# One gather of 16 KB rows per token, lookup sums on GpSimd, and sixteen tokens' sums in one bank

## Chip, cores and metric

The kernel runs on one core of one Trainium2 chip. The metric is device time in microseconds (us): the median of several executions, of which one more is profiled. The whole inference step is one launch.

## The reference

One layer of a decoder trunk for 320 tokens (256 of a prompt and 8 x 8 sampled), model width 2048, float32. After a first half (convolution, DeltaNet and attention branches, gated, merged and projected) comes the PEER feed-forward, on which the change bears:

```python
q = (xblk @ w_q).reshape(PEER_BLOCK, PEER_HEADS, 2, PEER_DK // 2)
t1, i1 = lax.top_k(s1, PEER_TOPK)
t2, i2 = lax.top_k(s2, PEER_TOPK)
cand = t1[..., :, None] + t2[..., None, :]
cidx = i1[..., :, None] * PEER_N_KEYS + i2[..., None, :]
top, pos = lax.top_k(cand, PEER_TOPK)
eidx = jnp.take_along_axis(cidx, pos, axis=-1)
gate = jax.nn.softmax(top, axis=-1)
act = jax.nn.gelu(jnp.einsum('td,thkd->thk', xblk, expert_u[eidx]))
return jnp.einsum('thk,thkd->td', gate * act, expert_v[eidx])
```

Each token takes 8 heads x 16 = 128 experts out of 16384. Of each it needs a row of `expert_u` (8 KB) for a dot product and a row of `expert_v` (8 KB) for a weighted sum: 2 MB per token. A residual add and a final norm follow.

## The kernel before

**Stages.** The tokens are two blocks, 128 (N0) and 192 (N1). The first half runs for all of them up to the branches; then merge, output projection and queries run for block 0 alone (`merge0`, `out0`, `pq0`), its top-k follows, and from then on the experts of tokens 0 to 127 are worked off one by one with one step of block 1's merge, output, queries and top-k beside each token (`second_block(s)`, s the token's number). The constants name the steps: merge to 60 (MERGE_END), output to 76, norm and transpositions to 84, queries from 84 (QUERY_AT), top-k from 89 to 121 (TOPK_AT, LISTS_AT). Tokens 128 to 319 have nothing beside them but the finishing of spans of output rows.

**One token.** Its 128 experts lie one per partition. GpSimd (POOL) issues an indirect DMA of 128 rows of `peer_u` (L2153) and one of `peer_v` (L2156), each into one of four slots. TensorE copies the hidden row to all partitions, from three bfloat16 parts per token, eight tokens' parts being 24 partitions of `hb` (`spread_token`, L1008). VectorE (DVE) multiplies and adds (`dot`, L2008, two halves), ScalarE (ACT) makes gelu and the weight (`weigh`, L1344 and L1346), and TensorE adds the 128 weighted v rows (L1025), eight matmuls of a token into one row of a bank. Eight tokens share a bank, banks 4 and 5 by turns; ACT copies a full bank out and issues four DMAs to `experts` in HBM (`store_group`, L1351 and L1354), after it has weighed the second token of the next eight.

**Who waits for whom.** TensorE's order for token r is: spread of r+1, the step of block 1, sum of r. The spread waits for the dot of the token before it (the four banks), the sum for the weight and the v rows. POOL's order is u(n+4), which waits for the dot of n (`dotted`), then v(n+4), which waits for the sum of n (`summed`). SP issues all weight tiles (1 MB each, 8 KB per partition) through a ring of five slots and the parts of the hidden rows through its own queue. In the merge steps a token takes one tile and every fourth two; ACT's tanh of the gates (`gate`, L1281) frees the bank of the next tile, and the last gate of a merge column is run at the first step of the next but one, behind the weighing of that token.

**Top-k** (`topk_part`) is DVE's, in four parts per head, 8 heads: parts 0 and 1 for the two score lists (L1856 to L1874, with the sum of candidates L1870), part 2 for the candidates, part 3 for the experts' numbers: a comparison with the positions (L1897), a product (L1902), a sum over 16 (L1904) and the joining of two digits (L1906). For block 0 all parts run in a row as TensorE delivers two score tiles per head (L548 for the queries, L870), ACT copying them (L1264). TensorE then waits (`pe.wait_ge(picked, PH)`, before L910), transposes the experts' numbers and goes on; POOL's first gather needs them.

```python
            for k in range(2):
                merge_tile(0, k)
            pe.wait_ge(picked, PH)
            nc.tensor.transpose(ps[2][:, 0:P], tk0["efull"][:, 0, :], ident[:]).then_inc(summed, SLOTS - 1)
            nc.tensor.transpose(ps[0][:, 0:P], tk0["efull"][:, 0, :], ident[:]).then_inc(lists_turned, 1)
            merge_tile(0, 2)
```

## Time and profile before

| | us |
|---|---|
| median of 3 runs | 3649.05 (3648.63 to 3650.09) |
| the profiled run | 3649.91, span 3648.2 |
| busy: TensorE, weight loads | 3092.8, 2062.8 |
| busy: DVE, ACT, POOL | 1793.6, 614.8, 793.4 |
| DMA, queue 0 (gathers) | 671.13 MB in 92160 packets |
| DMA, queue 1 (SP) | 401.87 MB in 104316 packets |

A busy time is the sum of an engine's instructions; a matmul's end is modelled. A DMA share is the time that packets took, over 16 engines and the stretch; it can pass 1 a little, as packets overlap. A row of the trace names line, engine, operation, output <- input, and, in brackets, the idle time ahead and what ended it.

### The profile page before, as it was taken

Reading aid. Unit: us, or ns where it says so; the run is one execution under the profiler, and the core shown is the slowest. Engines: PE = TensorE matmul, PEld = TensorE weight load, DVE = VectorE, ACT = ScalarE, POOL = GpSimd, SP = SyncE. Lnnn points to the kernel's source line nnn. Section 1 sums busy time; section 2 is a strip of 40 time slices with the busy share of each in tenths; the row PEclk is TensorE's granted clock in tenths of the full one; section 3 lists DMA queues with packets and bytes.
Section 4 is the critical chain, followed back from the end, with each engine's and each line's share of the span. In section 5 each row is a group of like instructions: output and inputs, shape, how many; then the busy total and the mean of one; then the engine's idle time right before and its main releaser. Section 6 shows DMA issues by size and latency. Waiting matters only on the chain.

```text
span 3648.2 us, 49711 instructions
## 1 busy us (share of the span) xinstructions
PE 3092.8 (85%) x17492; PEld 2062.8 (57%) x17492; DVE 1793.6 (49%) x4200; ACT 614.8 (17%) x1634; POOL 793.4 (22%) x891
## 2 busy tenths in 40 slices
PE   8989999999998999998999999798656666665565
PEld 7766777777776699998888887565100000000000
DVE  4496666665665200017333333469844444444444
ACT  1001222222222100011111011121211111111111
POOL 1000211111121000001222222223433333333332
PEclk9999999999999999999999999889755555555555
DMA  5343333333342688878999999999999999999998
GB/s 219 139 139 132 124 110 128 127 123 105 128 132 78 258 291 296 291 252 309 419 419 419 417 419 417 416 409 411 388 410 418 418 418 415 416 418 414 414 417 344
DMA packets 203590, 1096.10 MB, mean 300 GB/s; under 512 B 27420, under 2 KB 69276, under 8 KB 76076
## 3 DMA queue, kind: packets, MB, share of 16 engines
q0 software_dynamic: 92160, 671.13, 44.8%
q1 hardware_dynamic: 104316, 401.87, 30.8%
q10 hardware_dynamic: 7008, 21.67, 1.5%
q8 instruction: 69, 1.13, 0.1%
q14 instruction: 37, 0.30, 0.0%
HBM read 1062.88 MB, written 31.64 MB: 300 GB/s over the span
## 4 chain that ended last, share of the span: by engine, by line
PE 44%; DMA 27%; DVE 17%; issue 8%; POOL 2%; ACT 1%; DVEq 0%; ACTq 0%; POOLq 0%; SPq 0%
PE psum L548 27%; DMA branches<-in_peer_u,idx 23%; PE psum L639 7%; DMA ring<-in_peer_u,idx 4%; DVE branches L2008 2%; DVE branches L1510 2%; PE psum L1025 2%; DVE branches L1613 2%; DVE ring L2008 1%; PE psum L718 1%; PE psum L709 1%; PE psum L715 1%; DVE rs L1721 1%; POOL ring L2133 1%; PE psum L1008 1%
## 5 line engine op out<-in xcount | busy, mean ns | idle before, releaser
L2008 DVE CUSTOM_DVE_ANT_0 ring<-ring,psum 128x1024 f32<-128x1024 f32 x480 | 566.6, 1218 | 581.3 <-DMA ring<-in_peer_u,idx 507.9
L548 PE MATMUL psum<-hT,ring 128*128 128x128 f32 (+2 forms) x4768 | 793.6, 327 | 13.5 <-DMA ring<-in_w_glu 10.9
L548 PEld LDWEIGHTS psum<-hT,ring 128*128 128x128 f32 x4768 | 711.2, 194 | 88.1 <-issue 20.1
L1008 PE MATMUL psum<-shared,selb 24*128 24x512 bf16 x1280 | 303.5, 524 | 446.6 <-DVE dots L2008 445.4
L1008 PEld LDWEIGHTS psum<-shared,selb 24*128 24x128 bf16 x1280 | 56.1, 96 | 1017.1 <-DVE dots L2008 931.1
L639 PE MATMUL psum<-hT,ring 128*128 128x320 f32 x2112 | 622.9, 435 | 1.0 <-issue 1.0
L639 PEld LDWEIGHTS psum<-hT,ring 128*128 128x128 f32 x2112 | 380.0, 191 | 139.1 <-issue 17.6
L1344 ACT ACTIVATE ge<-dots 128x1 f32<-128x1 f32 x320 | 94.4, 295 | 1477.8 <-DVE dots L2008 1477.8
L2008 DVE CUSTOM_DVE_ANT_0 branches<-branches,psum 128x1024 f32<-128x1024 f32 x160 | 189.1, 1219 | 241.7 <-DMA branches<-in_peer_u,idx 205.1
L548 PE MATMUL psum<-branches,ring 128*128 128x128 f32 (+1 forms) x2048 | 295.4, 303 | 1.2 <-issue 1.2
L2153 POOL DMA_INDIRECT ring<-in_peer_u,idx x240 | 232.8, 970 | 284.7 <-DVE dots L2008 249.4
L548 PEld LDWEIGHTS psum<-branches,ring 128*128 128x128 f32 x2048 | 285.9, 192 | 4.7 <-issue 4.7
L548 PE MATMUL psum<-mm,ring 128*128 128x128 f32 (+2 forms) x1504 | 250.7, 328 | 1.2 <-DVE mm L1812 1.2
L548 PEld LDWEIGHTS psum<-mm,ring 128*128 128x128 f32 x1504 | 232.9, 192 | 17.5 <-issue 5.0
L1800 DVE SCALAR_TENSOR_TENSOR shared<-shared,psum 128x128 f32<-128x128 f32 (+1 forms) x96 | 28.0, 319 | 396.8 <-PE psum L548 396.8
L2127 POOL TENSOR_TENSOR mm<-mm,shared 128x256 f32<-128x256 f32 (+1 forms) x112 | 101.0, 935 | 244.7 <-DVE mm L1653 244.7
L1510 DVE SCALAR_TENSOR_TENSOR branches<-branches,dwp 128x256 f32<-128x256 f32 x464 | 137.9, 377 | 0.0
L1025 PE MATMUL psum<-branches,wz 128*8 128x512 f32 x640 | 126.4, 875 | 13.0 <-ACT wz L1346 8.4
L2156 POOL DMA_INDIRECT vmem<-in_peer_v,idx x80 | 75.1, 939 | 265.2 <-PE psum L1025 257.7
L1025 PE MATMUL psum<-vmem,wz 128*8 128x512 f32 x640 | 126.6, 877 | 5.5 <-ACT wz L1346 3.3
L1025 PE MATMUL psum<-kmem,wz 128*8 128x512 f32 x640 | 128.6, 890 | 2.6 <-ACT wz L1346 0.3
L1025 PE MATMUL psum<-mm,wz 128*8 128x512 f32 x640 | 127.5, 883 | 3.0 <-DMA mm<-in_peer_v,idx 0.8
(428 smaller groups left out, 2866.8 us busy)
## 6 DMA issues: line engine op xcount, KB each, us to landing
ring<-in_w_merge SPq DMA_DIRECT2D x160, 1024.0 KB, 6.1
ring<-in_w_head SPq DMA_DIRECT2D x64, 1024.0 KB, 5.7
ring<-in_w_outp SPq DMA_DIRECT2D x32, 1024.0 KB, 7.1
ring<-in_w_pq SPq DMA_DIRECT2D x32, 1024.0 KB, 8.9
ring<-in_w_att SPq DMA_DIRECT2D x24, 1024.0 KB, 6.1
ring<-in_w_mem SPq DMA_DIRECT2D x16, 1024.0 KB, 4.8
ring<-in_w_glu SPq DMA_DIRECT2D x16, 1024.0 KB, 6.0
out_qkv_out<-ring ACTq DMA_DIRECT2D x16, 520.5 KB
```

Source lines behind the costliest of these rows:

```text
L548: last = mat(out, ring[:, j, (k0 + kt) * P:(k0 + kt + 1) * P], src[:, kt, :], start=kt == 0, stop=kt == kts - 1)
L639: last = mat(ps[j][:, 0:TOKENS], ring[:, j, kt * P:(kt + 1) * P], hT[:, kt, :], start=kt == 0, stop=kt == KT - 1)
L709: last = mat(ps[4][:, u * P:(u + 1) * P], lt[:, l, u * P:(u + 1) * P], tn[:, u, :], start=True, stop=True)
L1008: last = mat(ps[q][:, :], selb[32 * q:32 * q + 24, j, :], hb[32 * q:32 * q + 24, g_, :], start=True, stop=True)
L1025: last = mat(psum[32 * q:32 * q + group, 4 + g_, :], wz[:, g_, r % group, :], v_slots[s][:, q * 512:(q + 1) * 512], start=r % group == 0, ...
L1344: fn(ge[:, g_, j:j + 1], dots[:, g_, j, 0:1], ACT.Gelu_apprx_tanh, bias=dots[:, g_, j, 1:2]).then_inc(ge_ready, 1)
L1510: st(v.scalar_tensor_tensor(acc_, src, w, acc_, ALU.mult, ALU.add))
L1613: st(v.reciprocal(nrm[:, :, :], nrm[:, :, :]))
L2008: v.tensor_tensor_reduce(out=u, in0=u, in1=x, scale=1.0, scalar=0.0, op0=ALU.mult, op1=ALU.add, accum_out=dots[:, g_, j, half_:half_ + 1]) ...
L2127: g.tensor_tensor(lt[:, l, 0:units * P].rearrange("p (u n) -> p u n", u=units), at3[:, 0:units, :], lm[:, l, :].unsqueeze(1).to_broadcast( ...
L2153: g.indirect_dma_start(u_slots[s], None, io["peer_u"], at_).then_inc(u_in[s], 16)
L2156: g.indirect_dma_start(v_slots[s], None, io["peer_v"], at_).then_inc(v_in[s], 16)
```

## The change

The two tables become one with 16 KB rows (u, then v), and a token's two gathers one, into one of four joint slots; for this `ring` and `mm`, and `kmem` and `vmem`, become one tensor each. The gather waits for the sum of the token four before. Sixteen tokens' sums go to sixteen rows of bank 4 and are stored at once, ahead of the first weighing of the next sixteen. The hidden rows' parts are loaded as 32 partitions (24 used). In the first 128 tokens POOL's loop is unrolled and takes the row numbers from `eT`, without a copy. For seven of eight heads of either top-k the product and the sum over 16 move from DVE to POOL (`lookup_sums`, five instructions: a product of 512 elements per partition for block 0 and 1024 for block 1, then sums of halves), and DVE joins the digits in part 1 of the next head; POOL does block 1's between two gathers (SUMS_AT). In TensorE's order the transposition of the experts' numbers moves into the middle of the second merge tile. Waits for `store` counts, the last eight tokens (still in bank 5) and unchanged neighbours are left out here.

```diff
--- before.py
+++ after.py
-        ring = sb("ring", [P, 8, D])
+        ring_mm = sb("ring_mm", [P, 8 * D + KT * TOKENS])
...
-        u_slots = [ring[:, 5, :], ring[:, 6, :], ring[:, 7, :], b0[:, 0:D]]
-        v_slots = [b0[:, D:2 * D], mmf[:, 0:D], kflat, vflat]
+        uv_slots = [ring_mm[:, 5 * D:7 * D], b0, ring_mm[:, 7 * D:9 * D], kv[:, :]]
+        u_slots, v_slots = [x[:, 0:D] for x in uv_slots], [x[:, D:] for x in uv_slots]
...
-        wz = sb("wz", [P, 2, 8, 8])
+        wz = sb("wz", [P, 16, 16])
...
-        hparts = nc.dram_tensor("hparts", (UT, 3, D), BF16, kind="Internal").ap()
+        PAD = 8
+        hrows = nc.dram_tensor("hrows", (PAD + 3 * UT, D), BF16, kind="Internal").ap()
+        hparts = hrows[PAD:, :].rearrange("(t m) d -> t m d", m=3)
...
+        SUMS_AT = {PART_AT[4 * h + 3] + TOPK_AT + SLOTS: h for h in range(PH - 1)}
...
-                rows_ = hparts[bass.ds(16 * i + 8 * g_, group)].rearrange("t m d -> (t m) d")
+                rows_ = hrows[bass.ds(48 * i + 24 * g_, 32)]
                 for q in range(4):
-                    sp.dma_start(hb[32 * q:32 * q + 24, g_, :], rows_[:, q * 512:(q + 1) * 512]).then_inc(hb_in[g_], 16)
+                    sp.dma_start(hb[32 * q:32 * q + 32, g_, :], rows_[:, q * 512:(q + 1) * 512]).then_inc(hb_in[g_], 16)
...
-            for k in range(2):
-                merge_tile(0, k)
+            merge_tile(0, 0)
+            arrived("merge1", 1, 0)
+            pe.wait_ge(merge_read[2], KT)
+            for kt in range(KT // 2):
+                mat(regions[1], ring[:, 1, kt * P:(kt + 1) * P], h1_[:, kt, :], start=kt == 0, stop=False)
             pe.wait_ge(picked, PH)
             nc.tensor.transpose(ps[2][:, 0:P], tk0["efull"][:, 0, :], ident[:]).then_inc(summed, SLOTS - 1)
             nc.tensor.transpose(ps[0][:, 0:P], tk0["efull"][:, 0, :], ident[:]).then_inc(lists_turned, 1)
+            for kt in range(KT // 2, KT):
+                last = mat(regions[1], ring[:, 1, kt * P:(kt + 1) * P], h1_[:, kt, :], start=False, stop=kt == KT - 1)
+            last.then_inc(tiles_done, 1)
...
-                        last = mat(ps[q][:, :], selb[32 * q:32 * q + 24, j, :], hb[32 * q:32 * q + 24, g_, :], start=True, stop=True)
+                        last = mat(ps[q][:, :], selb[32 * q:32 * q + 32, j, :], hb[32 * q:32 * q + 32, g_, :], start=True, stop=True)
...
-                    pe.wait_ge(v_in[s], 64 * i + 16 * (r // 4) + 16)
-                    if r % group == 0:
-                        pe.wait_ge(acc_read[g_], i)
+                    pe.wait_ge(uv_in[s], 64 * i + 16 * (r // 4) + 16)
+                    if r == 0:
+                        pe.wait_ge(acc_read[0], i)
                     for q in range(4):
...
+                            last = mat(psum[32 * q:32 * q + 2 * group, 4, :], wz[:, r, :], v_row,
+                                       start=r == 0, stop=r == 2 * group - 1, skip_group_check=True)
...
-            def store_group(i, g_):
-                act.wait_ge(summed, 16 * i + group * (g_ + 1) + SLOTS)
-                act.wait_ge(experts_out[g_], 64 * i)
-                fn(osb[:, g_, :], ps[4 + g_], ACT.Copy).then_inc(acc_read[g_], 1)
-                act.wait_ge(acc_read[g_], i + 1)
+            def store_tokens(i, n):
+                act.wait_ge(summed, 16 * i + n + SLOTS)
+                act.wait_ge(experts_out[0], 64 * i)
+                fn(osb[:, 0, :], ps[4], ACT.Copy).then_inc(acc_read[0], 1)
+                act.wait_ge(acc_read[0], i + 1)
                 for q in range(4):
-                    act.dma_start(experts[bass.ds(16 * i + 8 * g_, group), q * 512:(q + 1) * 512], osb[32 * q:32 * q + group, g_, :])\
-                        .then_inc(experts_out[g_], 16)
+                    act.dma_start(experts[bass.ds(16 * i, n), q * 512:(q + 1) * 512], osb[32 * q:32 * q + n, 0, :])\
+                        .then_inc(experts_out[0], 16)
...
                     act.wait_ge(g8_ready, 2 * i + g_ + 1)
+                    if not g_ and not first:
+                        store_tokens(i - 1, 2 * group)
                     for j in range(group):
                         weigh(i, group * g_ + j)
-                        if j == 1:
-                            if g_:
-                                store_group(i, 0)
-                            elif not first:
-                                store_group(i - 1, 1)
+                        if final and g_ and j == 1:
+                            store_tokens(i, group)
...
+                    if h:
+                        dve.wait_ge(um_ready, H + summed_heads(tk, h))
+                        join_digits(tk, h - 1)
...
+                    same = v.tensor_tensor(eq, fdig.rearrange("p x n -> p (x n)").unsqueeze(2).to_broadcast([P, 2 * units * TOPK, TOPK]),
+                                           iota16[:].unsqueeze(1).to_broadcast([P, 2 * units * TOPK, TOPK]), ALU.is_equal)
+                    if h < PH - 1:
+                        same.then_inc(at_ready, 1)
+                    else:
...
-                dve.wait_ge(u_in[s], 64 * i + 16 * (r // 4) + 16)
+                dve.wait_ge(uv_in[s], 64 * i + 16 * (r // 4) + 16)
...
+            def lookup_sums(tk, h):
+
+                eq = tk["eq"]
+                e4 = eq.rearrange("p (x k) r -> p x k r", x=2 * tk["units"])
+                i4 = tk["i16"].rearrange("p x t k -> p (x t) k").unsqueeze(2).to_broadcast([P, 2 * tk["units"], TOPK, TOPK])
+                pool.wait_ge(at_ready, H + summed_heads(tk, h) + 1)
+                st(g.tensor_tensor(e4, e4, i4, ALU.mult))
+                for w in (8, 4, 2):
+                    st.wait()
+                    st(g.tensor_tensor(eq[:, :, 0:w], eq[:, :, 0:w], eq[:, :, w:2 * w], ALU.add))
+                st.wait()
+                g.tensor_tensor(tk["e12"].rearrange("p x n -> p (x n)"), eq[:, :, 0], eq[:, :, 1], ALU.add).then_inc(um_ready, 1)
...
+            lookup_sums(tk0, 0)
+            pool.wait_ge(part_taken, 3)
+            pool.wait_ge(rest_ready, 1)
+            g.tensor_tensor(hres0, hres0, parts[:, 1, :], ALU.subtract).then_inc(rest_ready, 1)
...
-                        pool.wait_ge(dotted[1], n + 1)
-                        g.indirect_dma_start(u_slots[s], None, io["peer_u"], at_).then_inc(u_in[s], 16)
                         pool.wait_ge(lists_ready, 1)
                         pool.wait_ge(summed, n + 1)
-                        g.indirect_dma_start(v_slots[s], None, io["peer_v"], at_).then_inc(v_in[s], 16)
+                        g.indirect_dma_start(uv_slots[s], None, io["peer_uv"], at_).then_inc(uv_in[s], 16)
+                        if beside and n in SUMS_AT:
+                            lookup_sums(tk1, SUMS_AT[n])
...
-    arr["peer_u"] = a["peer_u"][0]
-    arr["peer_v"] = a["peer_v"][0]
+    arr["peer_uv"] = np.concatenate([a["peer_u"][0], a["peer_v"][0]], 1)
```

## Rows read from the trace of the kernel before

**Rows 1.** Busy shares of the DMA engines in 40 slices of the span, from the page.

```profile
DMA  5343333333342688878999999999999999999998
```

**Rows 2.** Table of stretches: us; busy PE, PEld, DVE, ACT, POOL; PEclk, DMA, GB/s.

```profile
1736.20:2056.20 320.00, 320.00 (x2082) 267.58 (x2081) 110.93 (x209) 35.68 (x117) 76.24 (x85) 1.00 1.01 419
...
2500.00:2649.00 149.00, 103.89 (x568) 48.88 (x564) 132.09 (x404) 30.11 (x93) 56.27 (x59) 0.77 0.98 395
...
2757.90:3310.50 552.60, 335.58 (x1298) 35.66 (x1296) 256.07 (x432) 90.89 (x258) 205.73 (x229) 0.50 1.01 417
```

**Rows 3.** Waits of VectorE between 2760 and 3260 us: us in total, times, longest.

```profile
DVE ring L2008 <- DMA ring<-in_peer_u,idx: 199.4, 74, 3.3
```

**Rows 4.** Table of stretches for line L1346, once per token: busy us, PEclk, DMA, GB/s.

```profile
1736.00:2221.50 485.50, 17.69 (x60) 1.00 1.01 418
...
2649.00:3310.00 661.00, 37.39 (x127) 0.50 1.01 416
```

**Rows 5.** DMA queues in 2760:3260, in 16.5:22.8 and in 2382.5:2387.6 (the last two).

```profile
q0 software_dynamic: 28356, 206.51, 100.1%
...
q1 hardware_dynamic: 175, 2.81, 104.8%
...
q10 hardware_dynamic: 111, 1.36, 62.6%
q0 software_dynamic: 97, 0.67, 35.0%
```

**Rows 6.** Timeline of one token, 2940 to 2947 us: start, us, instruction.

```profile
2940.05 1.22 DVE L2008 CUSTOM_DVE_ANT_0 ring<-ring,psum 128x1024 f32<-128x1024 f32 x1 [3.25 <-DMA ring<-in_peer_u,idx]
...
2946.04 0.94 POOL L2156 DMA_INDIRECT branches<-in_peer_v,idx  x1 [1.91 <-PE psum L1025]
```

**Rows 7.** DVE and POOL around the first top-k: chain of waits, then timeline and lines.

```profile
1656.14 0.61 DVE vmem L1859 x3
...
1664.29 0.61 DVE vmem L1859 x3
...
1647.84 2.80 DVE L1870 TENSOR_TENSOR vmem<-vmem 128x256 f32<-128x256 f32 x1
...
1646.27 4.09 POOL L2140 TENSOR_TENSOR mm<-mm 128x2048 f32<-128x2048 f32 x1 [10.42 <-ACT mm L1241]
...
L1904 DVE TENSOR_REDUCE vmem<-vmem 128x32 f32<-128x512 bf16 x8 | 5.5, 686 | 0.3
...
L1902 DVE TENSOR_TENSOR vmem<-vmem 128x512 bf16<-128x512 bf16 x8 | 3.4, 424 | 0.3
```

**Rows 8.** Timeline of TensorE, 1678 to 1725 us.

```profile
1678.09 3.74 PE L548 MATMUL psum<-hT,ring 128*128 128x128 f32 x32
...
1681.89 3.74 PE L548 MATMUL psum<-hT,ring 128*128 128x128 f32 x32
...
1704.74 0.45 PE L910 MATMUL psum<-ident,vmem 128*128 128x128 f32 x1 [7.21 <-DVE vmem L1906]
...
1705.19 7.88 PE L548 MATMUL psum<-branches,ring 128*128 128x192 f32 x32
...
1724.48 0.40 PE L1008 MATMUL psum<-shared,selb 24*128 24x512 bf16 x4
```

**Rows 9.** The chain of waits in stage A: start, us, what.

```profile
1751.33 10.60 PE psum L548 x64
1761.93 0.97 PE psum L1025 x8
...
1783.33 10.60 PE psum L548 x64
```

**Rows 10.** Timeline of ScalarE in stage A: one store of sums.

```profile
1862.31 0.58 ACT L1351 ACTIVATE shared<-psum 128x512 f32<-128x512 f32 x1
1862.92 1.32 ACTq L1354 DMA_DIRECT2D experts<-shared  x4
```

**Rows 11.** Timeline of the end, 3639 us: the last token's sum.

```profile
3639.34 1.90 PE L1025 MATMUL psum<-vmem,wz 128*8 128x512 f32 x8 [3.03 <-ACT wz L1346]
```

More of the change, by code:

```diff
@@ L195, in build @@
         zs = view(seven, at, TOKENS)
-        mmf = mm[:, :, :].rearrange("p a b -> p (a b)")
+        mmf = ring_mm[:, 8 * D:]
         at = [0]
@@ L331, in build @@
         hb_in, hb_before = (qst_in, qwin_out), 16 * H
-        u_in, v_in = ([sem(f"{n}{s}") for s in range(4)] for n in ("u_in", "v_in"))
+        uv_in = [sem(f"uv_in{s}") for s in range(4)]
         in_memq, MEM_PARTS = (in_mem, w_in[4], w_in[5]), ((0, 4), (4, 10), (10, 16))
         SLOTS = 4
+        SUMS_AT = {PART_AT[4 * h + 3] + TOPK_AT + SLOTS: h for h in range(PH - 1)}
         part_taken = sem("part_taken")
@@ L346, in build, with summed_heads @@
         regions = [ps[6][:, 0:N1], ps[7][:, 0:N1]]
+        def summed_heads(tk, h):
+            return h + (0 if tk is tk0 else PH - 1)
         def tile_step(n):
@@ L516, in _ @@
                         token_parts(PAIRS - 1, g_)
-                for g_ in two:
-                    sp.wait_ge(experts_out[g_], 64 * (8 * (t + 1) if t < 2 else PAIRS - g_))
+                sp.wait_ge(experts_out[0], 64 * (8 * (t + 1) if t < 2 else PAIRS))
                 sp.wait_ge(in_late, 32 + 16 * t)
@@ L2135, in _ @@
                 st.leave(H)
-            for m in two:
-                pool.wait_ge(part_taken, m + 2)
-                if m:
-                    pool.wait_ge(rest_ready, m)
-                g.tensor_tensor(hres0, hres0, parts[:, m, :], ALU.subtract).then_inc(rest_ready, 1)
-            def gather_pair(i):
+            def lookup_sums(tk, h):
[5 more added lines that the diff above has]
+                for w in (8, 4, 2):
+                    st.wait()
+                    st(g.tensor_tensor(eq[:, :, 0:w], eq[:, :, 0:w], eq[:, :, w:2 * w], ALU.add))
+                st.wait()
+                g.tensor_tensor(tk["e12"].rearrange("p x n -> p (x n)"), eq[:, :, 0], eq[:, :, 1], ALU.add).then_inc(um_ready, 1)
@@ L2143, in gather_pair @@
+            pool.wait_ge(part_taken, 2)
+            g.tensor_tensor(hres0, hres0, parts[:, 0, :], ALU.subtract).then_inc(rest_ready, 1)
+            lookup_sums(tk0, 0)
+            pool.wait_ge(part_taken, 3)
+            pool.wait_ge(rest_ready, 1)
+            g.tensor_tensor(hres0, hres0, parts[:, 1, :], ALU.subtract).then_inc(rest_ready, 1)
+            def gather_pair(i, beside=False):
                 for g_ in two:
-                    g.tensor_copy(idx8[:, g_, :], eT[:, bass.ds(16 * i + 8 * g_, group)]).then_inc(idx_ready, 1)
@@ L2145, in gather_pair @@
-                    pool.wait_ge(idx_ready, 2 * i + g_ + 1)
+                    if not beside:
+                        g.tensor_copy(idx8[:, g_, :], eT[:, bass.ds(16 * i + 8 * g_, group)]).then_inc(idx_ready, 1)
+                        pool.wait_ge(idx_ready, 2 * i + g_ - 15)
                     for j in range(group):
                         s, n = j % 4, 16 * i + group * g_ + j
-                        at_ = bass.IndirectOffsetOnAxis(ap=idx8[:, g_, j:j + 1], axis=0)
-                        pool.to_reg(n + 1)
-                        pool.wait_ge(lists_ready, 1)
-                        pool.wait_ge(dotted[1], n + 1)
-                        g.indirect_dma_start(u_slots[s], None, io["peer_u"], at_).then_inc(u_in[s], 16)
+                        at_ = bass.IndirectOffsetOnAxis(ap=eT[:, n:n + 1] if beside else idx8[:, g_, j:j + 1], axis=0)
+                        if not beside:
+                            pool.to_reg(n + 1)
@@ L2154, in gather_pair @@
                         pool.wait_ge(lists_ready, 1)
                         pool.wait_ge(summed, n + 1)
-                        g.indirect_dma_start(v_slots[s], None, io["peer_v"], at_).then_inc(v_in[s], 16)
+                        g.indirect_dma_start(uv_slots[s], None, io["peer_uv"], at_).then_inc(uv_in[s], 16)
+                        if beside and n in SUMS_AT:
+                            lookup_sums(tk1, SUMS_AT[n])
+            for h in range(1, PH - 1):
+                lookup_sums(tk0, h)
@@ L2158, in _ @@
             pool.wait_ge(stored, 32)
             pool.wait_ge(lists_ready, 1)
-            with pool.Fori(0, 8) as i:
-                gather_pair(i)
+            for i in range(8):
+                gather_pair(i, beside=True)
             pool.wait_ge(lists_ready, 3)
```

57 lines of the change are left out of this document (31 added, 26 removed).

## The prediction

> **What bounds the kernel now.** I read the slices of the page first, then one table of stretches, then the waits of the engine that reads the gathered rows. From about 1710 us to the end the sixteen DMA engines are busy in every slice [rows 1]; before it they are not, and there TensorE sets the pace. So the second half is the one to price, in three stages [rows 2]. Stage A (tokens 0 to 60, beside the second block's merge) has DMA at 1.01 and TensorE busy for all 320 us of the first stretch: both are at their limit. Stage B (tokens 60 to 128) has DMA nearly full, and its end has DVE at 132.1 of 149 us. Stage C (tokens 128 to 320) has gathers alone: DMA 1.01, DVE and TensorE half idle. What DVE waits for there is the DMA of the u rows, nothing else [rows 3]. Per token: A took 485.5 us for 60 tokens, 8.09 us; C took 661 us for 127, 5.20 us, with the two interruptions by finished spans inside [rows 4]. The profiled span is 3648.2 us, its run 3649.9; the median of the runs is 3649.05, so I subtract from 3649.
>
> **Fewer, larger packets.** In C queue 0 moved 206.51 MB in 500 us with a share of 100.1%, that is 8008 engine-us for 201670 KiB: 39.7 ns per KiB, 318 ns for each 8 KB row with its part of the completion packets (28356 packets, of which some 25200 are rows). No row of before gathers 16 KB. The nearest rows are a load of 20 KB lines from HBM and a store of 12 KB lines, both while the engines were full: 104.8% of 6.3 us for 2.81 MB is 38.5 ns per KiB, and 62.6% of 5.1 us for 1.36 MB is 38.5 too [rows 5]. At that price a 16 KB row takes 616 ns against 635 for two of 8 KB. Part of these 19 ns is an overlap: the shares in C add up to a little over 100%, so a packet's recorded time covers about 4 ns of its neighbour's, and there are half as many neighbours. That leaves 15 ns per row. Each engine carries 8 such rows per token: 0.12 us per token. One completion packet less per engine, and sums stored by 16 engines with half the packets on the busiest, are counted in that. Bounds: 0.01 us per token if the cost goes by bytes alone, 0.20 if the stores' engines are the slow ones and all 19 ns and the store packets are saved. I take 0.12, since two rows of larger packets agree. Over 320 tokens: **-38 us** (range -3 to -64). Whether it is all gained depends on DMA staying full.
>
> **The joint slot.** Now u(n+4) is issued after the dot of n and v(n+4) after its sum; then both go after the sum. In C a dot starts at 2940.05, when its row has landed, and POOL starts the issue that its token's sum releases at 2946.04, for 0.94 [rows 6]: 6.9 us from landing to the end of the next issue, some 8 with its start. Four slots at 5 us are 20 us, so over two gathers stay queued: no cost. In A the spreads, sums (0.97) and tiles (10.60 for two) of two tokens can lie between dot and sum [rows 9], 18 us of a cycle of 32; 14 us are left for a gather: still no cost by itself. POOL issues one gather per token, not two.
>
> **Top-k of the first block.** Heads 1 to 7 no longer do L1902 and L1904 on DVE: 0.42 + 0.69 us and their gaps, 1.2 us of a head's 8.15 (head starts at 1656.14 and 1664.29 [rows 7]), so 6.95. But TensorE gives a head's two score tiles every 2 x 3.80 = 7.6 us (1678.09, 1681.89 [rows 8]), so DVE becomes paced by it: head 7 starts near 1689.4 and ends near 1697.6, where the transposition of the experts' numbers now waits until 1704.74. **-7 us**. POOL's sums are 512+256+128+64+32 elements; at 4.09 us for 2048 [rows 7] that is 2.0 us and five starts, under the 3.3 us until the next head's L1870. There a row warns: L1870 took 2.80 us for 256 elements, where L1902 takes 0.42 for 512, while POOL's L2140 ran [rows 7]. The Trainium skill (SBUF — State Buffer, Who interferes with whom) says that a DVE instruction with two SBUF inputs and a GpSimd one that reads SBUF shut each other out; the row agrees. One such block is expected at most and the spare 0.6 us per head absorbs it; a block of 2.4 us in each of seven heads would cost 17 us and turn -7 into +10. From that point TensorE does the same work as before (half a merge tile moved behind the transposition), so the first spread, now at 1724.48 [rows 8], moves by the same 7.
>
> **Stage A.** TensorE alone needs 32.0 us for four tokens (1751.33 to 1783.33 [rows 9]), 8.0 each; it lost 5 us to late gathers in 60 tokens. Here the change adds a wait: ACT now takes the sums of tokens 0 to 15 at once, and must wait for the last of them before it weighs token 16. Behind that wait stand the copy 0.58, four DMA issues 1.32 [rows 10], the weighing 0.6, and the gate of the previous merge column, for which the next tile's bank waits: about 2.9 us of TensorE idle, three times (tokens 16, 32, 48), and the tile after a gap can run at the lower clock: 7.88 us for 5.4 after a gap of 7.2 [rows 8]. Together 9 to 15 us. The gathers do not wait meanwhile: up to three tokens' rows can be ahead (15 us of DMA work), and B, which is limited by DMA, takes them back. I charge **+5 us** for DMA idle (0 to 15). In B and C the same wait costs nothing: in C the sum is over before 2946.04 [rows 6], copy and issues take 1.9, and the next token is weighed only 5.1 us after the last; in B no tile waits for a gate.
>
> **Second top-k.** L1902 and L1904 go for seven heads: with two token columns and twice the elements of rows 7, so up to 2.2 us per head, 0.5 us per token where DVE is the limit (some 12 tokens). That is 6 us, but DMA has only 2% of idle there to give back [rows 2]: **-3 us**. POOL sums 1984 elements, 4 us, between two gathers that are over 5 us apart; hidden. If not, seven times up to 4 us.
>
> **Tail.** Before, the last u rows land 2.5 us before the last v rows and the last sum starts at 3639.34 [rows 11] just behind them. Now dot 2.4 and weighing 0.7 stand behind the joint landing: **+2 us**. Parts in 32 partitions instead of 24: two 1 KB rows per engine and DMA as before on the busiest engines, the other four join; matmuls as long. Zero, 0.02 us per token either way.
>
> **Sum:** -38 -7 +5 -3 +2 = -41; 3649 - 41 = **3608 us**.
>
> **Rivals.** (1) Forecast: 3608, own range 3590 to 3625. (2) The gather's time goes by bytes, or its rows still travel as 8 KB packets, so the change doesn't do what it says: -3 in place of -38; the gates' waits of A are then behind DMA, +3. 3649 -3 -7 +3 -3 +2 = 3641. For it: 8 KB rows of the gather and of tiles take the same time wherever DMA is full. Against: both larger packets in rows 5. (3) The upper bound: -64 for the rows and no idle, 3649 -64 -7 -3 +2 = 3577. It needs the stores' engines to be the slowest, which no row shows. (4) Slower: tiles starve in A. Where queue 10's 12 KB packets met the gather's 8 KB ones, 1.36 MB passed beside 0.67 [rows 5]: the queues seem to take turns packet by packet, so the larger one gets more. With 16 KB rows a tile of 8 packets per engine takes 8 x (0.616 + 0.314) = 7.4 us and a token needs 1.25 tiles: 9.3 us in place of 8.09, +72 over 60 tokens, and 260 x 0.12 = -31 elsewhere: 3649 +72 -31 -7 +2 = 3685. It decides if a gather is pending all the time. Against it: only one gather is asked for per token and takes 7.4 of 8 us, then tiles have all of the engines; no byte is lost. The Trainium skill (DMA: Bandwidth & Descriptors, Queues, rings and completion order) states this turn-taking at packet boundaries; the row agrees.
>
> **Numbers.** Chances: (1) 0.62, (2) 0.18, (3) 0.12, (4) 0.08. A measurement here can tell 0.2%, 7.3 us. (2) lies on that edge, half of it counts as no change: faster 0.83, same 0.09, slower 0.08. The range of 8 in 10 takes in (1), most of (2) and the near part of (3): 3582 to 3641.
>
> **What would show it.** Right: in C queue 0 with half the packets at about 620 ns, 421 to 428 GB/s, a gather every 4.98 us; the transposition of the experts' numbers near 1698; TensorE gaps at tokens 16, 32 and 48. Wrong: packets of 8192 bytes, a pace still at 5.1, L1870 long in every head, or tile waits of TensorE in A.

## The result, and the profile after

The kernel after takes 3636.45 us (median of 6 runs, 3631.66 to 3638.86), beside 3650.61 us for the kernel before (3648.63 to 3653.07, 6 runs). The ratio is 0.996, with a 95% interval of 0.995 to 0.997: 14.2 us faster, 0.4%. The forecast was 3608, 41 us faster. The sign was right and the time lies in the range, but the gain is a third of what was forecast. The profiled run took 3638.8, its span is 3636.2 (before 3648.2).

The first view is the table of stretches, the same three as in [rows 2].

```profile
1736.20:2056.20 320.00, 313.00 (x2014) 262.16 (x2012) 106.82 (x202) 34.01 (x112) 35.59 (x38) 0.99 1.00 413
2500.00:2649.00 149.00, 107.36 (x568) 49.64 (x560) 121.98 (x387) 28.73 (x90) 49.80 (x53) 0.75 0.96 393
2757.90:3310.50 552.60, 342.52 (x1320) 39.16 (x1320) 260.78 (x440) 89.89 (x255) 106.03 (x124) 0.50 1.01 423
```

In stage C the engines now move 423 GB/s for 417. In stage A it is 413 for 419, and TensorE, which before had no idle time there, has 7 us of it. At B's end VectorE works 10 us less, and the DMA share fell from 0.98 to 0.96: DMA did not fill the time that VectorE saved.

The queues of the 500 us that [rows 5] shows (packets, MB, share of 16 engines), and VectorE's waits in them, beside [rows 3]:

```profile
q0 software_dynamic: 14352, 208.97, 99.3%
q1 hardware_dynamic: 2380, 1.64, 1.1%
q10 hardware_dynamic: 768, 0.79, 0.4%
```

```profile
DVE ring_mm L2036 <- DMA ring_mm<-in_peer_uv,idx: 134.0, 50, 3.8
DVE branches L2036 <- DMA branches<-in_peer_uv,idx: 68.7, 25, 3.1
DVE kv L2036 <- DMA kv<-in_peer_uv,idx: 63.1, 25, 2.5
```

Half the packets, so the rows do travel whole: rival 2 is out in its form "the change doesn't do what it says". 99.3% of 500 x 16 us over 208.97 MB (204072 KiB) is 38.9 ns per KiB, 623 ns for a 16 KB row, where two of 8 KB took 635. The forecast had 616. VectorE still waits for rows in C and for nothing else.

TensorE between the first block's top-k and the first spread, beside [rows 8]:

```profile
1699.35 0.30 PE L919 MATMUL psum<-ident,kv 128*128 128x128 f32 x1 [3.42 <-DVE kv L1860]
...
1702.20 5.36 PE L554 MATMUL psum<-branches,ring_mm 128*128 128x192 f32 x32
...
1718.97 0.40 PE L1020 MATMUL psum<-shared,selb 32*128 32x512 bf16 x4
```

The transposition is at 1699.35 (before 1704.74) and the first spread at 1718.97 (before 1724.48): 5.4 and 5.5 us earlier, forecast 7. The addition of the candidates, L1870 before, is L1893 now (first the group by form, 1640 to 1700 us, instructions and mean ns, then the starts of heads 1 to 3 on VectorE, L1879, and what lies between them):

```profile
L1893 DVE TENSOR_TENSOR kv<-kv 128x256 f32<-128x256 f32 x8 | 7.0, 881 | 0.0
```

```profile
1645.50 0.49 DVE L1879 MAX8 kv<-kv 128x8 f32<-128x128 f32 x2 [0.72 <-ACT kv L1282]
...
1647.89 4.08 POOL L2182 TENSOR_TENSOR ring_mm<-ring_mm 128x2048 f32<-128x2048 f32 x1
...
1648.26 3.99 DVE L1893 TENSOR_TENSOR kv<-kv 128x256 f32<-128x256 f32 x1
...
1655.85 0.48 DVE L1879 MAX8 kv<-kv 128x8 f32<-128x128 f32 x2
...
1658.60 0.45 DVE L1893 TENSOR_TENSOR kv<-kv 128x256 f32<-128x256 f32 x1
...
1662.84 0.48 DVE L1879 MAX8 kv<-kv 128x8 f32<-128x128 f32 x2
```

The mean of 881 ns hides one long instruction. Of the eight, seven take 0.41 to 0.45 us (0.40 before), so the lookup sums on POOL cost VectorE next to nothing; the eighth takes 3.99. It ends just behind L2182, the subtraction of 2048 elements that is L2140 in the kernel before, as the one of 2.80 us does there [rows 7]. The first head's lookup sums now stand ahead of that subtraction, so it starts later and covers more of the addition. The Trainium skill (SBUF — State Buffer, Who interferes with whom) has GpSimd and a two-input DVE instruction exclude each other; these rows agree. Heads 2 to 7 start 6.98 us apart, where they were 8.15 apart: the 1.2 us per head came in full. The forecast's pace of 7.6 from TensorE's tiles did not bind, since TensorE was ahead by then. Seven heads save 8.2 us; the longer addition takes 1.2 of it, head 1's wait for its scores 0.7, and the first head begins 1.0 us later in this trace (1637.9 for 1636.9).

Now the boundary of two sixteens in stage A, token 16, first on TensorE and then on ScalarE (start, us, instruction, idle before and what ended it):

```profile
1847.06 5.36 PE L554 MATMUL psum<-branches,ring_mm 128*128 128x192 f32 x32
1852.35 1.05 PE L1042 MATMUL psum<-kv,wz 128*16 128x512 f32 x8
1853.34 0.40 PE L1020 MATMUL psum<-shared,selb 32*128 32x512 bf16 x4
1857.22 6.96 PE L554 MATMUL psum<-hT,ring_mm 128*128 128x192 f32 x31 [3.49 <-ACT shared L1299]
```

```profile
1853.52 0.60 ACT L1369 ACTIVATE shared<-psum 128x512 f32<-128x512 f32 x1 [14.99 <-PE psum L1042]
1854.15 2.04 ACTq L1372 DMA_DIRECT2D experts<-shared  x4
1856.24 0.29 ACT L1362 ACTIVATE ge<-dots 128x1 f32<-128x1 f32 x1 [2.12 <-issue]
1856.57 0.29 ACT L1364 ACTIVATE wz<-ge,g 128x1 f32<-128x1 f32 x1
1856.77 0.31 ACT L1299 ACTIVATE shared<-psum 128x192 f32<-128x192 f32 x1
```

ScalarE stands 15 us before the sum of token 15, then copies, issues four DMAs (2.04 us, where [rows 10] had 1.32), weighs token 16 and only then takes the gate that TensorE's next tile waits for. TensorE idles 3.49 us, and 31 of the 32 matmuls of its next tile take 6.96 us, where a whole tile elsewhere takes about 5.4. The chain is the one that the forecast named. The same gap stands at tokens 32 and 48 (3.51 and 3.37 us).

To see where time goes over the whole second half, the start of each token's dot in the trace after, minus that of the same token before, worked out from the two timelines (us; before's start in brackets):

```
token    0 (1725.3)  16 (1847.5)  20 (1879.5)  44 (2079.5)  60 (2206.3)  76 (2333.6)  128 (2645.9)  208 (3062.7)  319 (3636.3)
after     -5.5        -5.5         -0.3         -2.9         +3.5         -4.4          +3.2         -2.8         -11.2
```

By stage (first dot; 0 to 60; 60 to 128; 128 to 319; from there to the end), the forecast's terms beside what the two spans show:

```
            first dot   A: 0-60   B: 60-128   C: 128-319   end     sum
before      1725.3      481.0     439.6       990.4        11.9    3648.2
after       1719.8      490.0     439.2       976.1        11.1    3636.2
difference  -5.5        +9.0      -0.4        -14.3        -0.8    -12.0
forecast    -7          -2.2      -11.2       -23          +2      -41
```

(A: 60 x -0.12 + 5; B: 68 x -0.12 - 3; C: 192 x -0.12.) No stage failed alone: A is off by 11 us, B by 11, C by 9. Where a boundary of stages falls also moves with how many rows lie ready in slots there, so one of these lengths by itself is good to a few us: two of the runs below, store_later and sum_first, differ only from token 76 on, and A took 479.8 and 483.3 us in their traces, with first dots 4.2 us apart. What a part is worth is read from the medians.

### The profile page after: what moved, and what is told of

Read it like the earlier page. It is cut to its first block, busy times and chain, and to the rows that moved or that the text cites. A ratio compares the mean times of both kernels' runs of the same rounds, so it can differ in the third digit from the quotient of the medians.

```text
span 3636.2 us, 48697 instructions
## 1 busy us (share of the span) xinstructions
PE 3095.8 (85%) x17492; PEld 2070.5 (57%) x17492; DVE 1774.4 (49%) x4172; ACT 607.7 (17%) x1615; POOL 532.9 (15%) x625
## 4 chain that ended last, share of the span: by engine, by line
PE 50%; DMA 22%; DVE 15%; issue 8%; POOL 2%; ACT 2%; DVEq 0%; ACTq 0%; POOLq 0%; SPq 0%
PE psum L554 30%; DMA kv<-in_peer_uv,idx 19%; PE psum L645 7%; PE psum L1042 5%; DVE branches L1527 2%; DVE kv L2036 2%; DVE branches L1630 2%; PE psum L724 1%; PE psum L715 1%; PE psum L721 1%; DMA branches<-in_peer_uv,shared 1%; DVE rs L1738 1%; DMA kv<-in_peer_uv,shared 1%; PE psum L1020 1%; POOL ring_mm L2161 1%
## 5 line engine op out<-in xcount | busy, mean ns | idle before, releaser
L554 PE MATMUL psum<-hT,ring_mm 128*128 128x128 f32 (+2 forms) x4736 | 793.0, 328 | 23.2 <-ACT shared L1299 10.4
L554 PEld LDWEIGHTS psum<-hT,ring_mm 128*128 128x128 f32 x4736 | 710.5, 195 | 98.2 <-issue 31.6
L1020 PE MATMUL psum<-shared,selb 32*128 32x512 bf16 x1280 | 299.6, 524 | 415.9 <-DVE dots L2036 415.6
L645 PE MATMUL psum<-hT,ring_mm 128*128 128x320 f32 x2112 | 623.7, 435 | 1.0 <-issue 1.0
L2036 DVE CUSTOM_DVE_ANT_0 ring_mm<-ring_mm,psum 128x1024 f32<-128x1024 f32 x320 | 377.9, 1218 | 377.0 <-DMA ring_mm<-in_peer_uv,idx 247.7
L645 PEld LDWEIGHTS psum<-hT,ring_mm 128*128 128x128 f32 x2112 | 380.2, 191 | 139.4 <-issue 17.9
L554 PE MATMUL psum<-branches,ring_mm 128*128 128x128 f32 (+1 forms) x2048 | 292.8, 301 | 1.2 <-issue 1.2
L554 PEld LDWEIGHTS psum<-branches,ring_mm 128*128 128x128 f32 x2048 | 283.4, 191 | 4.7 <-issue 4.7
L1042 PE MATMUL psum<-ring_mm,wz 128*16 128x512 f32 x1216 | 240.4, 875 | 27.8 <-ACT wz L1364 21.8
L554 PE MATMUL psum<-ring_mm 128*128 128x128 f32 (+2 forms) x1504 | 250.7, 328 | 5.1 <-DMA ring_mm<-in_w_outp 3.9
L554 PEld LDWEIGHTS psum<-ring_mm 128*128 128x128 f32 x1504 | 232.9, 192 | 21.7 <-DMA ring_mm<-in_w_outp 5.1
```

What stands on the lines that cost most here:

```text
L554: last = mat(out, ring[:, j, (k0 + kt) * P:(k0 + kt + 1) * P], src[:, kt, :], start=kt == 0, stop=kt == kts - 1)
L645: last = mat(ps[j][:, 0:TOKENS], ring[:, j, kt * P:(kt + 1) * P], hT[:, kt, :], start=kt == 0, stop=kt == KT - 1)
L1020: last = mat(ps[q][:, :], selb[32 * q:32 * q + 32, j, :], hb[32 * q:32 * q + 32, g_, :], start=True, stop=True)
L1042: last = mat(psum[32 * q:32 * q + 2 * group, 4, :], wz[:, r, :], v_row, start=r == 0, stop=r == 2 * group - 1, skip_group_check=True)
L2036: v.tensor_tensor_reduce(out=u, in0=u, in1=x, scale=1.0, scalar=0.0, op0=ALU.mult, op1=ALU.add, accum_out=dots[:, g_, j, half_:half_ + 1]) ...
```

## The experiments

They were timed in three groups beside the kernel before, whose medians were 3650.5, 3650.6 and 3649.8 us; each gain is taken from the median of its own group. An interval on one gain is 3 to 5 us to either side, in small_rows 7. The theory that they test: the rows' gain is real but smaller than forecast, and only C can give it out freely; in A the new wait takes more than the gain; in B something other than DMA is late. Its rivals are that the joint slot costs time, and that POOL's sums hold the gathers up.

**store_later.** The store of the finished sixteen goes behind the first token's weighing and its step of the second block.

```
-                    if not g_ and not first:
-                        store_tokens(i - 1, 2 * group)
                     for j in range(group):
                         weigh(i, group * g_ + j)
...
                             second_block(16 * i + group * g_ + j)
+                        if not g_ and not j and not first:
+                            store_tokens(i - 1, 2 * group)
```

> The kernel after, with the store of the previous sixteen sums moved behind the first token's weighing and its step of the second block, in all pairs. Theory 1 (the three waits at tokens 16, 32 and 48 cost what the sum starts show, 5.25 us each, and DMA has the room to use them): token 60 comes 12 to 16 us earlier than in the kernel after, and the end 10 to 16 us earlier, 3620 to 3627. Theory 2 (A is held by DMA anyway, or the lead is taken back in B): the gaps go, but the end moves by under 4 us, 3632 to 3638.

Measured 3627.97 us (5 runs, 3624.17 to 3630.81), ratio 0.9934 (0.992 to 0.9947): 8.5 us under the kernel after. TensorE at token 16:

```profile
1854.51 1.05 PE L1042 MATMUL psum<-kv,wz 128*16 128x512 f32 x8
1855.49 0.40 PE L1020 MATMUL psum<-shared,selb 32*128 32x512 bf16 x4
1855.82 5.47 PE L554 MATMUL psum<-hT,ring_mm 128*128 128x192 f32 x32
```

No gap and a tile at 5.47 us. A took 479.8 us, 10.2 less than after, and the end came 7.3 us earlier in the span. The lost 10 us were the wait, as theory 1 had it, but the end gives back somewhat less than theory 1's 10 to 16; 3628 lies just past the upper end of its 3620 to 3627.

**rows_only** and **joint_slot_only.** The kernel before with one 16 KB gather per token into joint slots (first diff); and with its two tables and 8 KB rows, but u asked for after the sum as well (second). The first leaves sums in eights, parts in 24 partitions and lookups as they were.

```
-                        pool.wait_ge(dotted[1], n + 1)
-                        g.indirect_dma_start(u_slots[s], None, io["peer_u"], at_).then_inc(u_in[s], 16)
-                        pool.wait_ge(lists_ready, 1)
                         pool.wait_ge(summed, n + 1)
-                        g.indirect_dma_start(v_slots[s], None, io["peer_v"], at_).then_inc(v_in[s], 16)
+                        g.indirect_dma_start(uv_slots[s], None, io["peer_uv"], at_).then_inc(uv_in[s], 16)
```

```
-                        pool.wait_ge(dotted[1], n + 1)
+                        pool.wait_ge(summed, n + 1)
                         g.indirect_dma_start(u_slots[s], None, io["peer_u"], at_).then_inc(u_in[s], 16)
-                        pool.wait_ge(lists_ready, 1)
-                        pool.wait_ge(summed, n + 1)
                         g.indirect_dma_start(v_slots[s], None, io["peer_v"], at_).then_inc(v_in[s], 16)
```

> The kernel before, with one gather of 16 KB rows into joint slots and nothing else of the change. Theory 1 (the row's gain is 0.075 us per token and comes only where DMA sets the pace): 192 tokens of stage C give 13 to 16 us, A loses its late gathers' 5 us, B gives 0 to 3: 3630 to 3637. Theory 2 (the joint slot costs in A and B what the rows gain there): C gains 14 but A or B gets 3 to 8 us longer, 3638 to 3644. Theory 3 (the sums of sixteen bring the gain in C): within 5 us of before.

> The kernel before, two tables and 8 KB rows as they are, but the next u row is asked for only after the sum, with the v row. Theory 1 (joint slots are free, the row size is what counts): within 3 us of before. Theory 2 (asking late costs where tiles or top-k parts lie between dot and sum): 4 to 12 us slower, all of it before token 128, and C at its 5.10 us per token.

Measured: rows_only 3646.16 (11 runs, ratio 0.9988, 0.9979 to 0.9997), 4.3 us faster; joint_slot_only 3656.44 (11 runs, ratio 1.0015, 1.0006 to 1.0024), 6.0 us slower. The joint slot is not free, as theory 2 of both has it: of the 6.0 us, A shows 2.7 and B 2.2. By its time alone rows_only fits theory 3 (within 5 us of before) and lies above theory 2's 3638 to 3644; but C is 9.6 us shorter with sums still in eights, which theory 3 denies, and B 4.3 longer, as theory 2 says. The rows gave less than theories 1 and 2 had. The two runs differ in packet size (and in gathers per token) alone: 10.3 us. C took 980.8 us in rows_only, 990.4 in joint_slot_only as before. The queue of the gathers in rows_only, 2760 to 3260 us:

```profile
q0 software_dynamic: 14306, 208.36, 99.4%
```

That is 39.1 ns per KiB, 625 ns per row, 10 less than two small ones. Between the dots of tokens 160 and 240 a token takes 5.105 us before and 5.051 with large rows: 0.054 us, 6.8 ns for each of the 8 rows of an engine. The other 3 ns of the 10 may be overlap of records, of which the forecast took off 4; no run measures it. The forecast had 19 less 4.

The joint slot's price shows in VectorE's waits between 1725 and 2230 us, before and in joint_slot_only (us in total, times, longest):

```profile
DVE ring L2008 <- DMA ring<-in_peer_u,idx: 68.0, 19, 6.8
...
DVE branches L2008 <- DMA branches<-in_peer_u,idx: 40.7, 8, 6.2
```

```profile
DVE ring L2008 <- DMA ring<-in_peer_u,idx: 107.1, 26, 7.8
DVE branches L2008 <- DMA branches<-in_peer_u,idx: 54.3, 10, 7.4
```

109 us of waits for rows became 161, and A took 483.7 us for 481.0. 52 us of added waits made A only 2.7 us longer: most of them lie behind other work.

**second_on_vector.** The kernel after with the second block's lookup sums back on VectorE.

```
-                        if beside and n in SUMS_AT:
-                            lookup_sums(tk1, SUMS_AT[n])
...
-                    if h < PH - 1:
+                    if h < PH - 1 and tk is tk0:
                         same.then_inc(at_ready, 1)
```

> The kernel after, with the second block's lookup sums back on VectorE. Theory 1 (they are worth nothing in B, since neither VectorE's time nor POOL's sets its pace): within 3 us of the kernel after, 3633 to 3640. Theory 2 (POOL's sums hold gathers up in B): 3 to 8 us faster, B shorter by as much. Theory 3 (VectorE's saved 1 to 2 us per head count): 4 to 12 us slower.

Measured 3637.7 us (5 runs, 3636.35 to 3639.7), ratio 0.9964 (0.9951 to 0.9978), 1.3 us from the kernel after: theory 1. The sums are worth nothing in B and cost nothing there. POOL's sums do stand between gathers, but the rival that they hold B up falls.

**sixteen_sums_only.** The kernel before with sixteen sums in one bank and one store for them, placed as in store_later.

```
-wz = sb("wz", [P, 2, 8, 8])
+wz = sb("wz", [P, 16, 16])
...
+                            last = mat(psum[32 * q:32 * q + 2 * group, 4, :], wz[:, r, :], v_row,
+                                       start=r == 0, stop=r == 2 * group - 1, skip_group_check=True)
...
+                        if not g_ and not j and not first:
+                            store_tokens(i - 1, 2 * group)
```

> The kernel before, with the sums of sixteen tokens in one bank and one store of 16 partitions for them (placed behind the first token's step of the second block, as in the run store_later), and nothing else. The rows alone took stage C from 5.105 to 5.051 us per token, the whole change to 5.019. Theory 1 (the other 0.032 us per token are the stores, which take half the packets on the busiest engines): C at 5.07 and the end 5 to 8 us earlier than before. Theory 2 (they are the parts in 32 partitions): C at 5.10 and the end within 3 us of before.

Measured 3642.64 us (11 runs, ratio 0.9978, 0.9969 to 0.9987), 8.0 us faster. C's pace is 5.084 us per token, 0.022 under before, and C 3.7 us shorter. So the sums and their stores bring 4 us in C, a little less than theory 1's pace, while the end gains the 8 of its upper bound; A and B are shorter by 0.9 and 2.9 in its trace. Which of them does it, the stores' packets or the one bank, this run does not tell. With the store in the right place, this part is worth nearly twice the rows' net (4.3 us).

**first_lookup_only.** The kernel before with the first block's lookup sums on POOL and the transposition moved up (the hunks of the change, with `if h < PH - 1 and tk is tk0`).

> The kernel before, with the lookup sums of the first block's top-k on POOL and the transposition moved up, as in the change, and nothing else. Theory 1 (a start earlier by 5.6 us is kept, since from there on the two kernels do the same work at DMA's pace): first dot 5 to 6 us earlier and the end 4 to 6 us earlier. Theory 2 (A is bound by TensorE, B by VectorE's chain: still kept). Theory 3 (the lead is lost, because the weights' tiles or the rest of the second block come no sooner): within 2 us of before.

Measured 3646.16 us (11 runs, ratio 0.9988, 0.9979 to 0.9997), 4.4 us faster. The first dot came 5.6 us earlier, the dot of token 60 only 1.3: A took 485.3 us for 481.0. At token 76 the lead is 3.6 us again, and so it is at the end. Theories 1 and 2 named the size; that A gives part of it back, neither did.

**rows_and_first_lookup.** Both of these together, on the kernel before.

> The kernel before, with the 16 KB rows in joint slots and the lookup sums of the first block on POOL, sums in eights and parts in 24 partitions as before. Each alone measured -4.3 and -4.4 us. Theory 1 (they help each other: with rows of 8 KB DMA can't follow the earlier start, and A took 485.3 instead of 481.0 us; with rows of 16 KB it can, as in store_later): 60 tokens of A in 479 to 481 us and the end 11 to 15 us earlier than before, 3636 to 3640. Theory 2 (they only add up): 3641 to 3643.

Measured 3638.55 us (8 runs, 3635.4 to 3643.62; ratio 0.9971, 0.9961 to 0.9982), 11.3 us faster, A 478.7 us. The median lies in theory 1's range, but it is only 2.6 us more than the two parts added up (8.7), less than the interval on any of the three, so theory 2 is not out. For theory 1 speak the lengths of A after an earlier start: 485.3, 485.6 and 485.8 us in the traces with small rows (here and below), 478.0 to 483.3 in those with large ones and no wait at tokens 16, 32 and 48. TensorE needs 32.0 us for four tokens [rows 9], 480 for 60, and no run came more than 2 us under that. That DMA and TensorE limit A together is the reading that fits; it is not shown further.

**small_rows.** The run store_later with the row size alone undone: two gathers of 8 KB from two tables into the joint slot, in all tokens.

```
-                        g.indirect_dma_start(uv_slots[s], None, io["peer_uv"], at_).then_inc(uv_in[s], 16)
+                        g.indirect_dma_start(u_slots[s], None, io["peer_u"], at_).then_inc(uv_in[s], 16)
+                        g.indirect_dma_start(v_slots[s], None, io["peer_v"], at_).then_inc(uv_in[s], 16)
```

> The run store_later (3628 us), with every token's rows gathered as two of 8 KB from two tables into the joint slots: the row size alone is undone. Theory 1 (large rows give 0.055 us per token in C, 10 us, and 4 to 6 us in A, where they let it run at TensorE's 8.0 us per token): 3640 to 3645, C near 5.08 us per token. Theory 2 (they give C's share alone): 3636 to 3639. Theory 3 (my forecast's 0.12 us per token): 3655 or more.

Measured 3651.26 us (12 runs, 3649.61 to 3654.9 but for one of 3691.58, which is in the ratio: 1.0014, 0.9996 to 1.0032): 23.3 us over store_later, between theories 1 and 3. C took 985.9 us for 974.9 (11.0), A 485.6 for 479.8 (5.8), tokens 76 to 128 320.8 for 315.0 (5.8). So theory 1 was right for C and A, and missed a gain in B. But the run undoes more than the row size: POOL, which adds up block 1's lookups between gathers, now issues two gathers per token. VectorE's waits for these sums between 2340 and 2640 us, here and in store_later:

```profile
DVE branches L1860 <- POOL branches L2175: 13.1, 6, 2.6
```

```profile
DVE branches L1860 <- POOL branches L2175: 2.0, 2, 1.4
```

That is 11 us more of waiting in the engine that is busiest there, so part of B's 5.8 us can be POOL's second issue and not the packets. How much, no run tells. The cleaner price of the row size is the 10.3 us between rows_only and joint_slot_only, where POOL has no sums.

**small_rows_to_76.** The same for tokens 0 to 75 alone; 16 KB rows from token 76.

```
+                        if beside and n < SMALL:
+                            g.indirect_dma_start(u_slots[s], None, io["peer_u"], at_).then_inc(uv_in[s], 16)
+                            g.indirect_dma_start(v_slots[s], None, io["peer_v"], at_).then_inc(uv_in[s], 16)
+                        else:
+                            g.indirect_dma_start(uv_slots[s], None, io["peer_uv"], at_).then_inc(uv_in[s], 16)
```

> The run store_later, with the rows of tokens 0 to 75 gathered as two of 8 KB from two tables into the same joint slots; 16 KB rows from token 76 on. Theory 1 (TensorE's waits for tiles in A and near token 70 come from the size of the row packets, beside which a tile's packets of 8 KB get fewer turns): a tile lands 9.6 us after its issue again, not 17 to 23, the waits of TensorE for tiles in stretch 1725 to 2360 (16 us in store_later) go, and token 76 comes as early as in store_later or up to 5 us earlier, since the larger rows gained nothing there. Theory 2 (they come from the joint slot or the bunched gathers): tiles still land after 17 us and the waits stay. Theory 3 (the larger rows do gain 0.05 us per token in A): token 76 comes 3 to 4 us later.

Measured 3630.56 us (5 runs, 3630.21 to 3633.19), ratio 0.9948 (0.9934 to 0.9962). It asks about the fourth rival. The DMA issues between 1750 and 2040 us (KB each, median us to landing) in store_later, then in this run:

```profile
ring_mm<-in_w_merge SPq DMA_DIRECT2D x45, 1024.0 KB, 17.0
```

```profile
ring_mm<-in_w_merge SPq DMA_DIRECT2D x45, 1024.0 KB, 9.7
```

And the same between 2226 and 2310 us, again store_later first:

```profile
ring_mm<-in_w_outp SPq DMA_DIRECT2D x10, 1024.0 KB, 23.4
```

```profile
ring_mm<-in_w_outp SPq DMA_DIRECT2D x11, 1024.0 KB, 9.7
```

Beside large rows a weight tile takes 17 and 23 us to land, beside small ones 9.7 (9.6 in the kernel before). The other pair says the same: in the first window it is 17.3 in rows_only and 9.6 in joint_slot_only. So the size of the row packets does it, not the joint slot. (In the kernel after, with TensorE's three gaps, it is 11.7 and 19.2.) The tiles that are loaded ahead cover nearly all of it. Once they don't; TensorE in store_later near token 70:

```profile
2283.52 0.40 PE L1020 MATMUL psum<-shared,selb 32*128 32x512 bf16 x4
2291.18 8.43 PE L554 MATMUL psum<-ring_mm 128*128 128x192 f32 x32 [7.26 <-DMA ring_mm<-in_w_outp]
```

With small rows that wait is gone, but A is 6 us longer (485.8 for 479.8) and token 76 comes 4.5 us later than in store_later: theory 1 for the waits, theory 3 for the time. By token 121 that lag is gone, and the end is 2.6 us later in the medians. Against small_rows, which differs from token 76 on, the end is some 21 us earlier: nearly all that small_rows loses, it loses there. The Trainium skill (DMA: Bandwidth & Descriptors, Queues, rings and completion order) lets an engine change queues only at packet boundaries; the landing times agree, and the price is small.

**sum_first.** store_later with the sum ahead of the step of the second block for tokens 76 to 127, but for tokens with a query tile.

```
+                    sum_first = beside and 16 * i + r >= OUT_END and 16 * i + r not in QUERIES
-                    if beside:
+                    if beside and not sum_first:
                         second_block(16 * i + r)
...
                     last.then_inc(summed, 1)
+                    if sum_first:
+                        second_block(16 * i + r)
```

> The run store_later, with TensorE taking a token's sum ahead of its step of the second block for tokens 76 to 127, but for the tokens with a query tile. Theory 1 (in B the joint slot is refilled too late, because the sum stands behind the scores and the turning of the lists: at token 121 the sum came 9 us after the dot, and the dot of token 125 waited for its row): token 128 comes 2 to 5 us earlier than in store_later, and so does the end, 3623 to 3626. Theory 2 (B is paced by VectorE's chain and the refill costs nothing): within 1.5 us of store_later, 3628. Theory 3 (the scores come later and the top-k waits for them): slower than store_later.

Measured 3627.62 us (5 runs, 3621.98 to 3628.56), ratio 0.9937 (0.9923 to 0.9951): as store_later, theory 2. Token 121's sum came 3.1 us after its dot, not 7.2 as in store_later, and still VectorE waited for rows a few tokens later:

```profile
2619.87 1.22 DVE L2039 CUSTOM_DVE_ANT_0 branches<-branches,psum 128x1024 f32<-128x1024 f32 x1 [2.04 <-DMA branches<-in_peer_uv,shared]
...
2626.24 1.22 DVE L2039 CUSTOM_DVE_ANT_0 ring_mm<-ring_mm,psum 128x1024 f32<-128x1024 f32 x1 [4.01 <-DMA ring_mm<-in_peer_uv,shared]
```

When the top-k ends, three dots come 2.8 to 4.4 us apart, closer than the 5.0 us at which C gets its rows, and the wait comes in both orders.

**parts_24.** store_later with the rows' parts in 24 partitions as before.

```
-                rows_ = hrows[bass.ds(48 * i + 24 * g_, 32)]
+                rows_ = hparts[bass.ds(16 * i + 8 * g_, group)].rearrange("t m d -> (t m) d")
...
-                    sp.dma_start(hb[32 * q:32 * q + 32, g_, :], rows_[:, q * 512:(q + 1) * 512]).then_inc(hb_in[g_], 16)
+                    sp.dma_start(hb[32 * q:32 * q + 24, g_, :], rows_[:, q * 512:(q + 1) * 512]).then_inc(hb_in[g_], 16)
```

> The run store_later, with the rows' parts in 24 partitions as before. Theory 1 (the 32 partitions are worth nothing, as the forecast said): within 2 us of store_later, C at 5.02 us per token. Theory 2 (the 0.01 us per token of C that rows and sixteen sums leave open are theirs): 2 to 4 us slower, C at 5.03.

Measured 3627.23 us (5 runs, 3626.49 to 3628.59), ratio 0.9938 (0.9925 to 0.995); C at 5.023 us per token. The 32 partitions are worth nothing that can be told.

## Why the prediction was wrong in size

- **The rows' term, -38, is the step that failed, twice.** Its price was too high: 0.12 us per token, where C shows 0.054 for the rows and 0.022 for the stores that were counted in, 0.086 in the whole change (5.105 to 5.019). It came from a load of 20 KB lines and a store of 12 KB ones at 38.5 ns per KiB [rows 5], short bursts of other queues; the row itself goes at 38.9 to 39.1. And it was multiplied by 320 tokens, though [rows 2] had TensorE busy for all 320 us of the first stretch of A. A took 481.0 us before, and TensorE alone needs 480, so nearly nothing was to be had there. Undoing the row size alone cost 10.3 us in one pair of runs and at most 23.3 in the other, both well under 38.
- **The joint slot, 0, costs 6 us** (joint_slot_only). The forecast left 14 us of a cycle of 32 for a gather; but rows were late in A already (109 us of VectorE's waits), and asking for u later made that 161.
- **Stage A's wait, +5, cost 8.5** (after against store_later). Its mechanism and its TensorE price (some 3.5 us of idle and 1.5 of slower tile, three times: 15 us, the top of the forecast's 9 to 15) were right. That B takes most of the loss back was wrong here: of A's 10.2 us, 8.5 reach the end. Why is open. B can make up time, as small_rows_to_76 lost its lag of 4.5 us between tokens 76 and 121, while the kernel after did not: against store_later it is 8.1 us late at token 60, 1.3 at 76 and 6.0 at 121.
- **First top-k, -7:** the first dot came 5.5 us earlier (heads of 6.98 us as priced, one blocked addition of 3.99 for 2.80, and not TensorE's pace of 7.6), and with this part alone the end is 4.4 us earlier. **Second top-k, -3:** within what can be told, 0; POOL's sums are not quite hidden, as VectorE waits 4.7 us for them in five heads between 2340 and 2640 us. **Parts, 0:** 0. **Tail, +2:** -0.8 in the spans; with rows alone +0.4, and the sixteen sums took 0.8 from it.
- **The rivals.** (2), by bytes, named 3641 and came nearer in time than the forecast, but a row does get cheaper, by 0.054 us per token where (2) had 0.01. (3) is out. (4) has its mechanism in the traces (17 to 23 us for a tile's landing instead of 9.6, one 7 us wait) and not its price: the tiles loaded ahead hide nearly all of it.

The parts' own results do not add up: -4.3 (rows and slot), -8.0 (sums), -4.4 (first top-k) make -16.7, and store_later has -22.5. Rows and first top-k together give 11.3 for 8.7, perhaps since A follows an earlier start with large rows only. One part of the change was never run alone: POOL's unrolled loop, which takes the row numbers without a copy, is in all runs built on the kernel after and in none built on the kernel before. The difference, and B's part of small_rows, stay open; intervals of 3 to 5 us on each number leave room for some of it.

The version to keep is store_later: 3628 us, 0.66% under before, where the change as made has 0.4%.

## What to carry to other kernels

A saving on a full resource is bounded by the slack of the next full one: where a second engine is full as well (here 480 of A's 481 us), count next to nothing, and multiply the price by the tokens of the other stretches. A mean over instructions can hide one long one (881 ns here were seven of 0.44 us and one of 3.99): look at the single ones before naming a cause. A store that is moved to a group's boundary takes its ScalarE time and its wait with it: put it behind whatever gates the next tile, and look at that before the saving is judged. Test a bundled change part by part, since one misplaced wait (8.5 us here) can hide more than a third of what the bundle brings without it (22.5 us).

## What the hardware showed that was not expected

- Packets of 16 KB in one queue nearly double or more than double the time in which a 1 MB tile of 8 KB packets lands in another (9.6 in the kernel before, 17.0 and 23.4 us in store_later), at the same total rate (418 and 420 GB/s in 1750 to 2040 us).
- A two-input addition on VectorE that takes 0.40 us alone took 2.80 and 3.99 us beside a GpSimd subtraction of 4.08 us, and ended 0.3 us behind it both times; beside the tail of GpSimd's lookup sums it took 0.45.
- Four DMA issues of 16 partitions took ScalarE's queue 2.04 us, four of 8 partitions 1.32 [rows 10].
- Twice the row size is worth 1.1% of the gather's pace when all engines are full (5.105 to 5.051 us per token).
